# Triangle inverse by doubling: 64x64 products become 32x32 diagonal blocks, and the last level keeps one block

## The edit

In levels 1 to 4 both operands are nonzero only in their diagonal 32x32 blocks, as far as the masked merge reads the result. Each 64x64 product is replaced by two 32x32 products, and the four blocks of the two heads lie on four different row and column strips of the array. In level 5 only the block off the diagonal is formed: z from the second half of the rows, written to the first half of the partitions, and then u from the first half. The copies of ScalarE and the masked merges of VectorE keep their sizes and their order.

```diff
         heads = (slice(0, HD), slice(HD, P))
+        BK = HD // 2
+        level_blocks = [(slice(h * HD + b * BK, h * HD + b * BK + BK), slice(b * BK, b * BK + BK), slice(b * BK, b * BK + BK))
+                        for h in range(2) for b in range(2)]
+        last_block = [(slice(h * HD + BK, h * HD + HD), slice(0, BK), slice(BK, HD)) for h in range(2)]
...
                         for c in range(CH):
-                            for h in heads:
-                                last_ = small_mm(ps[p][h, c * HD:(c + 1) * HD], lnm[h, p, c, :],
-                                                 ut[q][h, p, c, 0, :])
+                            for r_, left, right in (level_blocks if n < LEVELS - 1 else last_block):
+                                out_rows = r_ if n < LEVELS - 1 else slice(r_.start - BK, r_.stop - BK)
+                                last_ = small_mm(ps[p][out_rows, c * HD + right.start:c * HD + right.stop],
+                                                 lnm[r_, p, c, left], ut[q][r_, p, c, 0, right])
                         last_.then_inc(*c_.inc(f"z{n}p{p}"))
...
                         for c in range(CH):
-                            for h in heads:
-                                last_ = small_mm(ps[2 + p][h, c * P:c * P + HD], ut[q][h, p, c, 1, :], zsb[h, p, c, :])
-                                if n < LEVELS - 1:
-                                    last_ = small_mm(ps[2 + p][h, c * P + HD:(c + 1) * P], zsb[h, p, c, :],
-                                                     ut[q][h, p, c, 1, :])
+                            if n == LEVELS - 1:
+                                for r_ in (slice(0, BK), slice(HD, HD + BK)):
+                                    last_ = small_mm(ps[2 + p][r_, c * P + BK:c * P + HD], ut[q][r_, p, c, 1, 0:BK],
+                                                     zsb[r_, p, c, BK:HD])
+                                continue
+                            for r_, b_, _ in level_blocks:
+                                last_ = small_mm(ps[2 + p][r_, c * P + b_.start:c * P + b_.stop], ut[q][r_, p, c, 1, b_],
+                                                 zsb[r_, p, c, b_])
+                            for r_, b_, _ in level_blocks:
+                                last_ = small_mm(ps[2 + p][r_, c * P + HD + b_.start:c * P + HD + b_.stop],
+                                                 zsb[r_, p, c, b_], ut[q][r_, p, c, 1, b_])
                         last_.then_inc(*c_.inc(f"u{n}p{p}"))
```

More of the change, by code:

```diff
@@ L513, in level @@
             return lvl[:, n, u * HD:(u + 1) * HD].bitcast(I32).unsqueeze(1).broadcast_to([P, copies, HD])
-        def level_blocks(n, copies):
-            return lvlb[:, n, :].bitcast(I32).rearrange("p (h s) -> p h s", h=2).unsqueeze(1).broadcast_to(
-                [P, copies, 2, HD])
         MIXES = (0, 1, 4, 5, 2, 3)
```

## What the kernel has to compute

```python
def step(state, inp):
    r_t, w_t, k_t, v_t, kk_t, a_t = inp
    sa = jnp.einsum('bhvk,bhk->bhv', state, kk_t)
    state = (state * w_t[:, :, None, :]
             - sa[..., None] * (kk_t * a_t)[:, :, None, :]
             + v_t[..., None] * k_t[:, :, None, :])
    y = jnp.einsum('bhvk,bhk->bhv', state, r_t)
    return state, y
# over 256 steps, in chunks of 64 frames
```

## The kernel as it stood

| what | value |
|---|---|
| median of three runs | 2988.98 us (2984.78 to 2996.46) |
| span of the profiled execution | 2990.9 us |
| TensorE busy over the span | 2792.8 us, 93% |
| VectorE busy | 2094.6 us, 70% |
| ScalarE busy | 1425.3 us, 48% |
| products of z in the trace (`ps<-ut,lnm`), 64x64 | 1280 instructions |
| products of u (`ps<-zsb,ut` and `ps<-ut,zsb`), 64x64 | 1280 and 1024 instructions |
| masked merge of levels 1 to 4 on VectorE | 64 of 733 ns (median) |
| masked merge of level 5 on VectorE | 16 of 444 ns (median) |

### One profiled run, no edit

How to read it: one execution, slowest core, us unless ns; L and a number is a source line. 1 busy time by engine, 2 the same in 40 slices (tenths; PEclk the granted TensorE clock), 3 DMA queues, 4 the chain that set the end, 5 groups by cost and what they waited for, 6 DMA issues and landing times. The chain is left out here.

```text
span 2990.9 us, 57141 instructions
## 1 busy us (share of the span) xinstructions
PE 2792.8 (93%) x22042; PEld 2457.7 (82%) x22042; DVE 2094.6 (70%) x2734; ACT 1425.3 (48%) x1977; POOL 143.9 (5%) x160
## 2 busy tenths in 40 slices
PE   4599998899999999996999999997989999999998
PEld 3499997788888888885888788886868888888887
DVE  7878877888888766558854455553886666666565
ACT  2233334555555554447753333332456666664433
POOL 0000000000000000000000223220100000000000
PEclk8699999999999999998999999998989999999999
DMA  9968888778888668783555331232956656666775
GB/s 316 320 234 292 304 287 272 255 265 278 283 280 282 212 191 266 233 254 95 179 179 174 109 99 64 86 93 67 345 170 187 188 180 189 185 183 220 244 252 170
DMA packets 513063, 634.25 MB, mean 212 GB/s; under 512 B 27160, under 2 KB 451976, under 8 KB 512648
## 3 DMA queue, kind: packets, MB, share of 16 engines
q1 hardware_dynamic: 508864, 628.91, 64.7%
q10 hardware_dynamic: 4040, 3.07, 0.3%
HBM read 629.79 MB, written 2.10 MB: 211 GB/s over the span
## 5 line engine op out<-in xcount | busy, mean ns | idle before, releaser
L1265 DVE TENSOR_TENSOR wlo<-raw,whi 128x1024 fp32r<-128x1024 f32 x792 | 964.1, 1223 | 504.4 <-ACT whi L814 502.6
L814 ACT ACTIVATE whi<-raw 128x1024 fp32r<-128x1024 f32 x792 | 833.2, 1058 | 891.9 <-PE ps L2000 528.1
L1997 PE MATMUL ps<-xs,whi 128*128 128x512 f32 x3328 | 1175.0, 398 | 29.2 <-DVE xs L1684 15.0
L2000 PE MATMUL ps<-xs,wlo 128*128 128x256 f32 x3328 | 934.0, 281 | 0.0
L1997 PEld LDWEIGHTS ps<-xs,whi 128*128 128x128 f32 x3328 | 627.6, 189 | 182.2 <-issue 27.0
L1997 PE MATMUL ps<-act,whi 128*128 128x512 f32 x1920 | 686.6, 401 | 22.9 <-DVE wlo L1265 22.8
L2000 PEld LDWEIGHTS ps<-xs,wlo 128*128 128x128 f32 x3328 | 630.9, 190 | 0.0
L2000 PE MATMUL ps<-act,wlo 128*128 128x256 f32 x1920 | 543.1, 283 | 0.0
L1997 PEld LDWEIGHTS ps<-act,whi 128*128 128x128 f32 x1920 | 366.9, 191 | 112.1 <-DVE wlo L1265 25.7
L2000 PEld LDWEIGHTS ps<-act,wlo 128*128 128x128 f32 x1920 | 369.2, 192 | 0.0
L1287 DVE SCALAR_TENSOR_TENSOR macc<-raw,cact,macc 128x1024 f32<-128x1024 f32 (+1 forms) x266 | 324.5, 1220 | 12.4 <-DMA raw<-in_mod_w 6.4
(11 more groups left out here) (272 smaller groups left out, 3039.9 us busy)
## 6 DMA issues: line engine op xcount, KB each, us to landing
raw<-in_ffn_w_in SPq DMA_DIRECT2D x352, 512.0 KB, 4.5
raw<-in_mod_w SPq DMA_DIRECT2D x272, 384.0 KB, 4.7
raw<-in_mod_w SPq DMA_DIRECT2D x192, 512.0 KB, 6.1
raw<-in_ffn_w_out SPq DMA_DIRECT2D x176, 512.0 KB, 4.7
raw<-in_fox_w_in SPq DMA_DIRECT2D x96, 512.0 KB, 5.9
raw<-in_fox_w_out SPq DMA_DIRECT2D x32, 512.0 KB, 7.1
raw<-in_rwkv_w_r SPq DMA_DIRECT2D x32, 512.0 KB, 4.3
raw<-in_rwkv_w_k SPq DMA_DIRECT2D x32, 512.0 KB, 3.4
```

What stands on the lines that cost most here:

```text
L814: sc.activation(whi[:, half, :, :].rearrange("p k n -> p (k n)"), slots[slot], ACT.Copy).then_inc(w_hi, 1)
L1265: v.tensor_tensor(wlo[:, half, :, :].rearrange("p k n -> p (k n)"), slots[slot], whi[:, half, :, :].rearrange("p k n -> p (k n)").bitcast( ...
L1997: pe.matmul(ps[bank + m][:, :], whi[:, half, k, m * P:m * P + P], src[:, kt, :, :].rearrange("p u s -> p (u s)"), start=kt == 0, stop=Fals ...
L2000: last = pe.matmul(ps[bank + m][:, 0:S], wlo[:, half, k, m * P:m * P + P], src[:, kt, 0, :], start=False, stop=kt == n * PIECE_KT - 1, ski ...
```

## Forecast, written ahead of the run

TensorE, busy 40.52 of 42 us a lap, was taken as the limit; of 7 us saved a lap about 4 land, eight laps giving 32 us off 2989, so 2957 us, between 2940 and 2995.

## Measured

Run time went up by 1.6%.

The changed kernel took 3034.7 us (median of four runs, 3030.1 to 3041.59) against 2989.89 us before: a ratio of 1.016, 95% interval 1.0135 to 1.0185. It is slower by 45 us, where 2957 us was forecast.

A forecast was written before the change was run, and what follows sets the result against it.

The forecast's parts named there:

- The array is the limit, so halved columns give halved time: Chunk stage, TensorE: z falls to about 0.55 and u to 1.05 us a level; with level five, some 7 us a lap.
- Whether instructions can be issued that fast decides it.: TensorE's small products: neighbouring products of different heads start 10 ns apart, so issue need not cost 30 ns each; some loss allowed.
- The way to the other side: 30 ns for each instruction whatever its columns, 3070 us.: Levels one to four: 384 added instructions cost 11 us a lap, kernel near 3070 us; slower by over 0.5%: chance 0.20.
- The granted clock stays at full speed.: Chunk stage: TensorE, busy 40.52 of 42 us at the full granted clock before, was taken to keep that clock.
- VectorE sets the start of the next lap, so 4 of 7 us land.: After level four, VectorE's full-size merges, with ScalarE behind, set the next lap's start; about 4 of 7 us a lap saved.
- Level five loses half.: Level five's products, about 2.1 us of a lap, also lose about half if the array stays the limit.

## Afterwards

### Why the prediction was wrong

The main cause is that TensorE ran out of code. The change doubles the instructions of levels 1 to 4 and halves the time of each, so 256 instructions of z and u (the two groups of products of a level), one block of code, can be through in 1.14 us; a new block was never there sooner than 2.19 us after its fetch had started, and wherever a pause of over 1 us followed, that fetch had started 0.66 to 3.92 us into the block before. The engine then paused up to 2.2 us in the middle of a group. In the changed kernel the gaps within z and u come to 42.6 us of the stage, against 0.9 us before; the kernel is 45 us slower. A second cause took the gain back: the stage's other products, at a lower granted clock, took 29.7 us longer, where z and u gained 28.1 us.

- *The array is the limit, so halved columns give halved time* (the forecast counted some 7 us a lap there). Pace: right in kind. A level's u fell from 2.06 to 1.28 us where the code was there, and over the stage the paced time of z and u fell by 28.1 us, 3.5 us a lap, which includes stretches at half clock. It was no gain, since 41.7 us of gaps came in its place.
- *Whether instructions can be issued that fast decides it.* Here the forecast failed. It looked at the distance of two neighbouring starts, found 10 ns, and took that as leave for a whole burst. The 10 ns held: the 128 instructions of a group of u start within 1.28 us. What did not hold was the supply behind it, which shows only over 256 instructions. Before, the fastest 256 took 4.35 us, and the stage had a single pause of this kind, of 1.23 us; but that pause, the size of a packet on the queue for code, 16384 bytes, and the count of 60 packets for the 15207 instructions of the stage stood in the trace before.
- *The way to the other side: 30 ns for each instruction whatever its columns, 3070 us.* The side was right and the mechanism wrong. With the doubled instructions given 64 columns each, as much array time as before, the kernel took 3016.2 us with 30.8 us of gaps in z and u and the clock at 0.97: the count costs, by blocks, not by a fixed time for each instruction.
- *The granted clock stays at full speed.* The sum took that as given, and it was the second error. In the changed kernel TensorE had 1.2 GHz for 119.5 us of the stage, 6.8 us before. The other products of the stage, which nothing in the change touches, took 244.0 instead of 214.3 us. The pauses are not needed for it: with only half of the 32x32 blocks formed, as many instructions as before, the pauses at block boundaries were 0.6 us in all, and the clock was still at half for 105.8 us; the other products took 244.6 us there and 213.3 with the change in level five alone, so that the stage was no shorter (351.6 and 348.8 us), although z and u took 34 us less. Pauses alone hardly lower it: with 64 columns for each small block it was at half for 23.9 us. There tiles and number of instructions are those of the changed kernel, so neither of the two alone lowers it; what the grant goes by stays open.
- *VectorE sets the start of the next lap, so 4 of 7 us land.* Not reached: in the changed kernel VectorE waits 2.34 us for TensorE before the merge of level four, 0.97 us before. With half of the blocks formed, where the code was there, the gaps of z and u that ended on ScalarE or VectorE came to 7.8 us; this loss is small there beside the 31.3 us that the clock cost.
- *Level five loses half.* Right: alone, with the same number of instructions, it made the stage 5.2 us shorter and the kernel 0.2% faster (0.9979, 0.9960 to 0.9999).

The account of the stage, before to after: z and u paced -28.1 us, gaps within them +41.7, other products +29.7, other gaps -3.7, in all +39.6 of the 43.1 us between the two profiled executions. Without the gaps in z and u the stage would have come out about 2 us shorter, an estimate from these four terms: code alone made the kernel slower, and the clock alone would have left it about even. With z alone made of small blocks and level five as in the change, a third of the added instructions, the kernel took 2976.6 us, 0.4% less than before, with 3.3 us of gaps in z and u and 10.2 us at half clock.

The Trainium skill, "Runtime: NRT & Kernel Launch", section "Instruction fetch mechanics", describes code that comes in blocks of 256 instructions, the next fetched while the present one runs. The trace agrees: 84 packets for the 21351 instructions of the stage, and a fetch that starts, in the median, 1.3 us after the block before was entered. The same section says that crossing a block boundary is mostly hidden; here 36 boundaries of the stage cost over 0.3 us each, 45.4 us in all, and the measurement decides.

The Trainium skill, "TensorE: Matmul & The Clock Gate", section "Wait — 56ns, not 53.3ns?", states that starts never come closer than about 25 ns, however few the columns. The section does not speak of tiles; for products on four different tiles the trace shows 10 ns, so here that is no floor for the engine as a whole.

### What to carry to other kernels

Before small products are split further, count instructions as well as columns: find the busiest 256 instructions of TensorE (loads, products and waits) in the trace, and ask how long they will take after the change; here the engine starved where that was under the 3.5 us of a round trip again and again (18% of all runs of 256 in the changed kernel, 22% with 64 columns for each small block), and hardly where it was rare (5% with small blocks in z alone). It is a sign and no sharp bound: before, with no run under 4.35 us, there was one such pause. A split that spares array time but not instructions belongs only where bursts are short: with the smaller level five, it gave 0.4% in z alone and cost 1.6% in z and u. And watch the granted clock of the stage's other products: here it took back all that the small ones saved.

### What the runs showed of the hardware

- Code reaches TensorE as packets of 16384 bytes, 256 instructions each; the fetch of a block started, in the median, 1.3 us after the block before it was entered (from 1.1 us ahead of that to 3.9 us behind it in the changed kernel). From the start of a fetch to the first instruction it took 2.19 us at least, and 3.53 us at least from one starved block to the next. The profile calls the pause "issue" and names no releaser.
- 32x32 products on four tiles of the array started 10 ns apart at full clock (128 instructions in 1.28 us) and 13 ns apart at half clock (56 from 1896.02 to 1896.76 us).
- TensorE was granted 1.2 GHz for 105.8 us of the stage with half of the blocks formed, without pauses at block boundaries (0.6 us in all): the lower clock came without them. With z alone made of small blocks it stayed up but for 10.2 us.
